# Loading expert weights as pairs of quarters in a hybrid decoder layer on one Trainium2 core

## The chip, the cores and the metric

The kernel is one program on 1 core of a Trainium2 chip. The metric is device time in microseconds: a median of 1078.09 us over 3 runs of the kernel before, which lie between 1076.62 and 1081.04. The engines are called PE (TensorE), DVE (VectorE), ACT (ScalarE), POOL (GpSimd) and SP (SyncE); SP only issues DMAs here.

## The reference

One decoder layer over 512 tokens of width 1024, all in f32. Two mixers run side by side (RWKV-7 and block-sparse attention), are merged by gates, and a mixture of experts follows. Only the last part matters here:

```python
# 4 groups x 8 experts = 32; each token takes the 2 best of its best group
xs = ht[tok]                                  # rows sorted by expert
hid = silu(ragged_dot(xs, w1, sizes)) * ragged_dot(xs, w3, sizes)   # w1, w3: (32, 1024, 512)
ys = ragged_dot(hid, w2, sizes) * weights                           # w2: (32, 512, 1024)
out = segment_sum(ys, tok, num_segments=T)
x = x + gate2 * out
```

Each of w1, w3 and w2 of an expert holds 2.097 MB; the 32 experts hold 201 MB.

## The kernel before, in words

The work ahead of the experts (projections, scan, attention, merge, routing) fills the time up to about 603 us and is not touched. The experts follow, one after another, `NEXP` = 32, `LAST` = 31, each with `SLOTS` = 64 rows; two experts are a pair, whose 128 rows are gathered by POOL and turned by PE (`do_rows`).

**On PE.** For expert e, `first_products(e)` waits until w1 and w3 of e have landed and makes the up products. The function `up` takes 8 slices k of the contraction; w1's result goes to bank 2 and w3's to bank 3, on two halves of the array at the same time. In the trace each slice shows as two steps, so an up product is 16 steps of the lines L2163 (w1) and L2164 (w3). Then `row_products(e)` multiplies two blocks of 128 tokens by the finished rows of an earlier pair (L2201, L2202), which scatters results to tokens; `second_product(e - 1)` makes the down product of the expert before (L2177, into bank 5), and `hidden_turned(e)` transposes the hidden rows (L2169). A call of `row_products` needs a `pair_hot` table from DVE and the pair's rows in two parts, high (ACT, L904) and low (DVE `rows_cut`, L1578). After the loop come `row_products(NEXP)`, `second_product(LAST)`, and the products of the last pair (L2277).

**On ACT and DVE.** ACT makes silu of bank 2 (L894) when `up_mm` counts e + 1 and copies the transposed hidden rows (L898). DVE multiplies them into `hid` (L1565), adds the row products into x (`add_products`, L1559) and empties bank 5 with the token's weight (`rows_out`, L1552), which counts `y_v`; PE waits for it before the next down product.

**On SP.** One queue issues all weights, in program order. There are `NSLOT` = 3 buffers for each of w1, w3 and w2, so expert e reuses the buffers of e - 3. `load_w13(e)` waits for `up_mm` >= e - 2, the finished up product of e - 3, then issues w1 (L469) and w3 (L480) whole, 2 MB each, a row of 4096 f32 in each partition. `load_w2(e - 1)` follows (L491), behind a wait for a down product. For experts 1 and 2 some loads go as quarters (`load_quarters`, L460), 1024 f32 in each partition. The last w2 goes in halves (L503). The w3 of expert 2 waits for the first gathers.

The transfers stand in the trace under the names of the memory they land in: w_ab, w_tok, w_ring and w_qkv are the expert buffers.

Of the kernel before, what the change touches and what calls it, by code (L numbers as in the profile page):

```python
# [19 lines left out]
KT = D // P  # L20
# [9 lines left out]
NEXP, GROUPS, EPG = 32, 4, 8  # L30
# [56 lines left out]
def hybrid_layer(nc, A, out):  # L87
# [5 lines left out]
    with ctx:  # L93
        def sem(name):
            return ctx.enter_context(nc.semaphore(name))
# [105 lines left out]
        NSLOT = 3  # L201
# [15 lines left out]
        W1_IN = [w_ab[:, :], w_tok[:, 1, :], w_ring[:, 4, :]]  # L217
        W3_IN = [w_tok[:, 0, :], w_ring[:, 1, :], w_qkv[:, :]]
        W2_IN = [w_ring[:, 2, :], w_ring[:, 3, :], w_ring[:, 0, :]]
# [34 lines left out]
        LAST_PAIR, LAST = NEXP // 2 - 1, NEXP - 1  # L254
# [36 lines left out]
            "ov_mm", "ov_half", "ov_hid", "ov_ht", "ov_hte", "ov_y", "ov_ys", "ov_out"))  # L291
        s_sum, s_final = [sem(f"s_sum{t}") for t in range(TT)], sem("s_final")
        hot_v, last_mm = sem("hot_v"), sem("last_mm")
        past, w2_last = sem("past"), sem("w2_last")
        s_lora_w, s_act_in = sem("s_lora_w"), sem("s_act_in")
        lora_mm, prep_mm, prep_a = sem("lora_mm"), sem("prep_mm"), sem("prep_a")
        scan_done, eprev_in = sem("scan_done"), sem("eprev_in")
        bonus_in, forms_done = sem("bonus_in"), sem("forms_done")
        turn_mm, turn_a, prep_done = sem("turn_mm"), sem("turn_a"), sem("prep_done")
        solve_mm, solve_v, solve_a = ([sem(f"{n}{k}") for k in range(NG)] for n in ("solve_mm", "solve_v", "solve_a"))  # L300
        chain_mm, chain_v, s_de2, out_y, out_a = sem("chain_mm"), sem("chain_v"), sem("s_de2"), sem("out_y"), sem("out_a")
        gn_mm, gn_v, gn_a = sem("gn_mm"), sem("gn_v"), sem("gn_a")

# [97 lines left out]
        def _(sp):  # L401
# [56 lines left out]
            def load_quarters(dst, src, landed):  # L458
                for q in range(4):
                    sp.dma_start(dst[:, 1024 * q:1024 * q + 1024], src[:, 1024 * q:1024 * q + 1024]).then_inc(landed, 16)  # L460

            def load_w13(e):
                c = e % NSLOT
                if e >= NSLOT:
                    sp.wait_ge(up_mm, e - NSLOT + 1)
                if e == 2:
                    load_quarters(W1_IN[c], w1_src[e], w1_in[c])
                else:
                    sp.dma_start(W1_IN[c], w1_src[e]).then_inc(w1_in[c], 16)  # L469
                if e == 1:  # L470
                    sp.wait_ge(out_mm, 2 * TT)
                elif e == 2:
                    load_w2(2)
                    for b in range(2):
                        sp.wait_ge(rows_in[b], 16)
                    sp.wait_ge(h2t_mm, KT)
                if e == 1:
                    load_quarters(W3_IN[c], w3_src[e], w3_in[c])
                else:
                    sp.dma_start(W3_IN[c], w3_src[e]).then_inc(w3_in[c], 16)  # L480

            def load_w2(e):
                c = e % NSLOT
                if e == 0:
                    sp.wait_ge(out_mm, TT)
                elif e >= NSLOT:
                    sp.wait_ge(w2_mm, e - NSLOT + 1)
                if e in (1, 2):
                    load_quarters(W2_IN[c], w2_src[e], w2_in[c])
                else:  # L490
                    sp.dma_start(W2_IN[c], w2_src[e]).then_inc(w2_in[c], 16)  # L491

            load_w13(0)
            load_w2(0)
            for e in range(1, NEXP):
                load_w13(e)
                if e == 1:
                    load_w2(1)
                elif e > NSLOT:
                    load_w2(e - 1)  # L500
            sp.wait_ge(w2_mm, LAST - NSLOT + 1)
            for half, landed in ((slice(0, 2048), w2_in[LAST % NSLOT]), (slice(2048, 4096), w2_last)):
                sp.dma_start(W2_IN[LAST % NSLOT][:, half], w2_src[LAST][:, half]).then_inc(landed, 16)  # L503

            n_over = sp.value_load(passes[0:1, 0:1], min_val=0, max_val=MAXOV)
            with sp.If(n_over > 0):
# [17 lines left out]
        MM_EVENTS = ["ab", "t0", "x"] + LEVELS + ["wu", "gh", "q"]  # L524
        V_EVENTS = ["me", "mo", "tt", "n0", "m0", "p1", "p2", "p3", "p4", "p5", "g", "q"]
        A_EVENTS = ["x", "nm1", "nm2", "nm3", "nm4", "m5", "wu", "h"]
        mm_at = lambda half, e: len(MM_EVENTS) * half + MM_EVENTS.index(e) + 1
        v_at = lambda half, e: len(V_EVENTS) * half + V_EVENTS.index(e) + 1
        a_at = lambda half, e: len(A_EVENTS) * half + A_EVENTS.index(e) + 1
# [16 lines left out]
        def _(act):  # L546
# [343 lines left out]

            turn_pair(0)
            for e in range(NEXP):
                act.wait_ge(up_mm, e + 1)
                act.activation(silu_a[:, :], bank[2][0:SLOTS, :], ACT.Silu).then_inc(silu_done, 1)  # L894
                if e % 2 and e < LAST:
                    turn_pair(e // 2 + 1)
                act.wait_ge(ht_mm, e + 1)
                act.activation(hidT[:, :, :].rearrange("p k n -> p (k n)"), bank[4][:, 0:4 * SLOTS], ACT.Copy).then_inc(ht_a, 1)  # L898
                if e and e % 2 == 0:
                    if e > 2:  # L900
                        act.wait_ge(prod_mm, TT * (e // 2 - 1))
                    for n in range(2):
                        act.wait_ge(y_v, 2 * (e - 1) + n + 1)
                        act.activation(rows_hi[:, 512 * n:512 * n + 512], pair_rows[:, 512 * n:512 * n + 512], ACT.Copy).then_inc(rows_cut_a, 1)  # L904
# [107 lines left out]
        def _(dve):  # L1012
# [542 lines left out]
            def add_products(e):  # L1555
                for q in (2 * e - 6, 2 * e - 5):
                    xx = x[:, q % TT, :].rearrange("p (a n) -> p a n", a=2)
                    dve.wait_ge(prod_mm, q + 1)
                    dve.tensor_tensor(xx, xx, product_banks(q)[:, :, :], ALU.add).then_inc(prod_v, 1)  # L1559

            def hidden(e):
                dve.wait_ge(silu_done, e + 1)
                if e:
                    dve.wait_ge(ht_mm, e)
                dve.tensor_tensor(hid[:, :], bank[3][SLOTS:P, :], silu_a[:, :], ALU.mult).then_inc(hid_v, 1)  # L1565
# [12 lines left out]
                    dve.tensor_tensor(rows_lo[:, c], pair_rows[:, c], rows_hi[:, c].bitcast(f32), ALU.subtract).then_inc(rows_cut_v, 1)  # L1578

            for e in range(NEXP):  # L1580
                hidden(e)
                if e == 0:
                    dve.wait_ge(slots_mm, 3)
                    rows_of(bank[7][0:SLOTS, :], NEXP, MAXOV, gather_v)
                    dve.tensor_copy(over_token, bank[7][0:SLOTS, 0:MAXOV])
                if e == 1:
                    seq(dve.memset(all_ones, 1.0))
                    seq(dve.tensor_tensor_scan(token_row, all_ones, all_ones, 0.0, ALU.mult, ALU.add))
                if e % 2:
                    pair_index(e // 2)  # L1590
                if e >= 3:
                    add_products(e)
                if e:
                    rows_out(e - 1)
                    if e % 2 == 0:
                        rows_cut(e // 2 - 1)
            add_products(NEXP)
            rows_out(LAST)

            n_over = dve.value_load(passes[0:1, 0:1], min_val=0, max_val=MAXOV)  # L1600
# [23 lines left out]
        def _(pe):  # L1624
# [533 lines left out]
            def up(c, b, ks=range(KT)):  # L2158

                w1, w3 = w13_view(W1_IN[c]), w13_view(W3_IN[c])  # L2160
                for k in ks:
                    rows = xT[:, k, SLOTS * b:SLOTS * b + SLOTS]
                    pe.matmul(bank[2][0:SLOTS, :], rows, w1[:, k, :], start=(k == 0), stop=(k == KT - 1))  # L2163
                    mm = pe.matmul(bank[3][SLOTS:P, :], rows, w3[:, k, :], start=(k == 0), stop=(k == KT - 1))  # L2164
                return mm
# [37 lines left out]
                    mm.then_inc(prod_mm, 1)  # L2203

            def first_products(e):
                c, turn = e % NSLOT, 16 * (e // NSLOT + 1)
                pe.wait_ge(xt_a, 2 * (e // 2) + (2 if e else 1))
                pe.wait_ge(w1_in[c], turn + (48 if c == 2 else 0))
                pe.wait_ge(w3_in[c], turn + (48 if c == 1 else 0))
                if e:  # L2210
                    pe.wait_ge(hid_v, e)
                if e == 0:
                    up(c, 0, range(0, KT // 2))
                    pe.wait_ge(xt_a, 2)
                up(c, e % 2, range(0 if e else KT // 2, KT)).then_inc(up_mm, 1)

            def hidden_turned(e):
                pe.wait_ge(hid_v, e + 1)
# [2 lines left out]
            def second_product(e):  # L2221
                c, turn = e % NSLOT, 16 * (e // NSLOT + 1)
                pe.wait_ge(ht_a, e + 1)
                pe.wait_ge(w2_in[c], turn + (48 if c else 0))
                if e:
                    pe.wait_ge(y_v, 2 * e)
                if e == LAST:
                    down(c, range(0, 2))
                    pe.wait_ge(w2_last, 16)
                down(c, range(2, 4) if e == LAST else range(4)).then_inc(w2_mm, 1)  # L2230

            do_rows(0)
            first_products(0)
# [3 lines left out]
            for e in range(1, NEXP):  # L2237
                first_products(e)
                if e % 2 and e < LAST:
                    do_rows(e // 2 + 1)  # L2240
                if e >= 3:
                    row_products(e)
                second_product(e - 1)
                hidden_turned(e)
            row_products(NEXP)
            second_product(LAST)

            n_over = pe.value_load(passes[0:1, 0:1], min_val=0, max_val=MAXOV)
# [64 lines left out]
```

## Time and profile before

| | |
|---|---|
| median of the timed runs | 1078.09 us |
| span of the profiled execution | 1074.4 us |
| time of the profiled execution beside its span | not listed |
| PE busy | 1016.6 us, 95% |
| DVE, ACT, POOL busy | 50%, 30%, 13% |
| queue of SP (q1) | 264.42 MB, 61.2% of 16 engines over the span |

Busy shares are means over the whole span, and the parts ahead of the experts have other limits than the experts have. A busy PE here means that a matmul was in the pipeline, not that it ran at its peak. The page cuts the span into 40 slices of some 27 us; the experts lie in slices 23 to 40.

### The profile page before, as it was taken

How to read it: one execution, taken by the hardware profiler on the slowest of the kernel's cores; microseconds unless marked ns; L12 is line 12 of the kernel's file. 1: busy time of each engine (PE TensorE's matmuls, PEld its weight loads, DVE VectorE, ACT ScalarE, POOL GpSimd, SP SyncE). 2: the span in 40 equal slices, each digit the busy share in tenths (PEclk: the TensorE clock that was granted, in tenths of full speed). 3: DMA queues.
4: the chain of work that ended last, by engine and by line, in shares of the span. 5: the costliest groups of instructions: out<-in, count | busy, mean ns of one | idle time of the engine just before them, and what ended most of it. 6: DMA issues, size and time to landing. Idle time of an engine off the chain costs nothing.

```text
span 1074.4 us, 19460 instructions
## 1 busy us (share of the span) xinstructions
PE 1016.6 (95%) x8572; PEld 661.9 (62%) x8572; DVE 534.8 (50%) x790; ACT 320.1 (30%) x552; POOL 140.5 (13%) x160
## 2 busy tenths in 40 slices
PE   5999999998998889999999899999999999999998
PEld 4777899998895668878788434444443434434343
DVE  4568851355537746575666424444333334333345
ACT  4467742043336861331333111111111111111110
POOL 0000000474963530000000100000000000000000
PEclk9999999999999999999999999999999999999999
DMA  9632021000004056466577799999999999999993
GB/s 362 241 118 93 26 79 42 2 15 5 4 5 157 8 176 239 153 220 231 184 305 273 288 419 428 426 427 427 426 426 427 426 427 427 426 429 425 428 425 128
DMA packets 46533, 273.27 MB, mean 254 GB/s; under 512 B 7360, under 2 KB 7504, under 8 KB 33008
## 3 DMA queue, kind: packets, MB, share of 16 engines
q1 hardware_dynamic: 43040, 264.42, 61.2%
q0 software_dynamic: 2400, 4.28, 1.1%
q10 hardware_dynamic: 1008, 3.31, 0.8%
q8 instruction: 68, 1.11, 0.4%
q14 instruction: 17, 0.14, 0.0%
HBM read 272.00 MB, written 4.19 MB: 257 GB/s over the span
## 4 chain that ended last, share of the span: by engine, by line
PE 73%; DMA 16%; DVE 4%; ACT 3%; issue 1%; POOL 1%; SPq 1%; DVEq 0%; POOLq 0%; ACTq 0%
PE banks L1676 29%; PE banks L2163 15%; DMA w_ring<-in_w 7%; PE banks L2177 7%; DMA w_qkv<-in_w 4%; DMA w_tok<-in_w 3%; PE banks L1832 2%; PE banks L2201 1%; PE banks L1834 1%; PE banks L1847 1%; DMA ring<-in_w_mix 1%; PE banks L2150 1%; PE banks L2169 1%; PE banks L2202 1%; ACT xT L889 1%
## 5 line engine op out<-in xcount | busy, mean ns | idle before, releaser
L1565 DVE TENSOR_TENSOR hid<-banks,silu_a 64x512 f32<-64x512 f32 x32 | 22.2, 693 | 212.9 <-ACT silu_a L894 212.9
L2177 PE MATMUL banks<-w_ring,hidT 128*64 128x512 f32 x512 | 116.9, 598 | 0.0
L2163 PE MATMUL banks<-w_tok,xT 128*64 128x512 f32 x176 | 79.3, 604 | 5.1 <-DMA w_ring<-in_w 5.1
L2163 PE MATMUL banks<-w_ab,xT 128*64 128x512 f32 x176 | 79.4, 605 | 3.5 <-DMA w_tok<-in_w 2.8
L1552 DVE SCALAR_TENSOR_TENSOR mod<-banks,row_weight,mod 64x512 f32<-64x512 f32 x64 | 47.9, 748 | 68.1 <-PE banks L2177 67.1
L894 ACT ACTIVATE silu_a<-banks 64x512 f32<-64x512 f32 x32 | 18.9, 592 | 209.4 <-PE banks L2164 209.4
L2164 PE MATMUL banks<-w_tok,xT 128*64 128x512 f32 x176 | 79.6, 606 | 0.0
L2164 PE MATMUL banks<-w_ring,xT 128*64 128x512 f32 x176 | 79.4, 605 | 0.0
L1559 DVE TENSOR_TENSOR x<-x,banks 128x1024 f32<-128x1024 f32 x60 | 71.8, 1219 | 8.7 <-PE banks L2202 8.3
L1676 PE MATMUL banks<-x_r,ring_r 128*128 128x512 f32 x192 | 75.4, 393 | 0.0
L2177 PEld LDWEIGHTS banks<-w_ring,hidT 128*64 128x64 f32 x512 | 34.0, 136 | 66.3 <-issue 66.1
L2163 PE MATMUL banks<-w_ring,xT 128*64 128x512 f32 x160 | 70.7, 595 | 4.1 <-DMA w_qkv<-in_w 4.1
L2164 PE MATMUL banks<-w_qkv,xT 128*64 128x512 f32 x160 | 70.8, 595 | 0.0
L1676 PE MATMUL banks<-ring_r,hT_r 128*128 128x256 f32 (+1 forms) x224 | 68.6, 329 | 2.0 <-DVE zr_r L1066 2.0
L989 POOL DMA_INDIRECT picked<-h_table,pair_slots x16 | 15.9, 994 | 363.8 <-PE banks L2150 355.3
L898 ACT ACTIVATE hidT<-banks 128x256 f32<-128x256 f32 x32 | 12.3, 384 | 170.4 <-PE banks L2169 170.4
L1676 PE MATMUL banks<-x_r,tokm_r 128*128 128x512 f32 x152 | 59.7, 392 | 0.0
L2201 PE MATMUL banks<-pairs_r 128*128 128x512 f32 x120 | 51.1, 426 | 4.6 <-ACT xT L889 4.6
L2163 PEld LDWEIGHTS banks<-w_tok,xT 128*64 128x64 f32 x176 | 23.6, 139 | 49.7 <-issue 49.3
L1359 DVE SCALAR_TENSOR_TENSOR mod<-ada_buf,small,mod 128x512 f32<-128x512 f32 x64 | 48.0, 750 | 11.9 <-DMA ada_buf<-in_w_ada 7.0
L2163 PEld LDWEIGHTS banks<-w_ab,xT 128*64 128x64 f32 x176 | 23.6, 139 | 47.8 <-issue 46.3
L730 ACT ACTIVATE ring<-banks 128x512 f32<-128x512 f32 (+1 forms) x64 | 33.0, 517 | 63.5 <-PE banks L1847 27.3
(383 smaller groups left out, 2309.0 us busy)
## 6 DMA issues: line engine op xcount, KB each, us to landing
w_ring<-in_w SPq DMA_DIRECT2D x48, 2048.0 KB, 31.9
w_tok<-in_w SPq DMA_DIRECT2D x22, 2048.0 KB, 29.8
w_ab<-in_w SPq DMA_DIRECT2D x11, 2048.0 KB, 26.8
w_qkv<-in_w SPq DMA_DIRECT2D x10, 2048.0 KB, 32.6
ada_buf<-in_w_ada SPq DMA_DIRECT2D x64, 256.0 KB, 3.4
w_ring<-in_w SPq DMA_DIRECT2D x16, 512.0 KB, 12.5
tokm<-in_w_gate SPq DMA_DIRECT2D x3, 2048.0 KB, 13.1
ring<-in_w_mix SPq DMA_DIRECT2D x5, 1024.0 KB, 4.9
```

The costliest lines, as they stand in the source:

```text
L730: act.activation(dst.rearrange("p h n -> p (h n)"), src, ACT.Copy).then_inc(solve_a[k], 1)
L894: act.activation(silu_a[:, :], bank[2][0:SLOTS, :], ACT.Silu).then_inc(silu_done, 1)
L1359: dve.scalar_tensor_tensor(mod[:, n, :], ada_buf[:, q % NADA, :], small[:, 8 + k:9 + k], mod[:, n, :], ALU.mult, ALU.add).then_inc(ada_use ...
L1552: dve.scalar_tensor_tensor(dst[:, 512 * n:512 * n + 512], bank[5][SLOTS * n:SLOTS * n + SLOTS, :], weight_of(e), gate2[:, n, :], ALU.mult, ...
L1559: dve.tensor_tensor(xx, xx, product_banks(q)[:, :, :], ALU.add).then_inc(prod_v, 1)
L1565: dve.tensor_tensor(hid[:, :], bank[3][SLOTS:P, :], silu_a[:, :], ALU.mult).then_inc(hid_v, 1)
L1676: mm = pe.matmul(dst, a[i][:, k, col_a], b[l][:, k, col_b], start=(k == 0 and n == 0), stop=(k == nk - 1 and n == 2))
L1832: mm = pe.matmul(b_[rows, at], tt_, inv, start=True, stop=True)
L2163: pe.matmul(bank[2][0:SLOTS, :], rows, w1[:, k, :], start=(k == 0), stop=(k == KT - 1))
L2164: mm = pe.matmul(bank[3][SLOTS:P, :], rows, w3[:, k, :], start=(k == 0), stop=(k == KT - 1))
L2177: mm = pe.matmul(bank[5][SLOTS * n:SLOTS * n + SLOTS, :], hidT[:, k, :], w2[:, k, 512 * n:512 * n + 512], start=(k == 0), stop=(k == 3))
L2201: pe.matmul(product_banks(q)[:, n, :], onto, rows_hi[:, 512 * n:512 * n + 512], start=True, stop=False)
```

## The change

w1 and w3 of experts 3 to 31 are loaded as four pairs of quarters. The load of a pair waits for the quarter of the up product of e - 3 that read this part, and PE waits for each pair by itself ahead of the steps that read it. `up_mm` counts quarters. w2 of expert 30 is loaded in halves and w2 of expert 31 in quarters, and the down product waits for each part. The row products of expert 31 move in behind the first quarter of its up product, and those that stood ahead of the last down product move in behind the third. DVE's order for the last expert is changed to match. The semaphores of the quarters are ones that earlier stages have done with, so waits count from a base.

```diff
+        w13_in = (solve_mm, solve_v, solve_a)
+        w2_part = ((w1_in[0], w1_in[2]), (w1_in[1], w3_in[0], w3_in[1], w3_in[2]))
...
+            def load_w13_parts(e):
+                c = e % NSLOT
+                for q in range(4):
+                    part = slice(1024 * q, 1024 * q + 1024)
+                    sp.wait_ge(up_mm, 4 * (e - NSLOT) + q + 1)
+                    sp.dma_start(W1_IN[c][:, part], w1_src[e][:, part]).then_inc(w13_in[c][q], 16)
+                    sp.dma_start(W3_IN[c][:, part], w3_src[e][:, part]).then_inc(w13_in[c][q], 16)
...
             load_w13(0)
             load_w2(0)
-            for e in range(1, NEXP):
-                load_w13(e)
-                if e == 1:
-                    load_w2(1)
-                elif e > NSLOT:
+            load_w13(1)
+            load_w2(1)
+            load_w13(2)
+            for e in range(NSLOT, NEXP):
+                load_w13_parts(e)
+                if NSLOT < e < LAST:
                     load_w2(e - 1)
-            sp.wait_ge(w2_mm, LAST - NSLOT + 1)
-            for half, landed in ((slice(0, 2048), w2_in[LAST % NSLOT]), (slice(2048, 4096), w2_last)):
-                sp.dma_start(W2_IN[LAST % NSLOT][:, half], w2_src[LAST][:, half]).then_inc(landed, 16)
+            for e in (LAST - 1, LAST):
+                sp.wait_ge(w2_mm, e - NSLOT + 1)
+                landed = w2_part[e - LAST + 1]
+                for q in range(len(landed)):
+                    part = slice(4096 // len(landed) * q, 4096 // len(landed) * (q + 1))
+                    sp.dma_start(W2_IN[e % NSLOT][:, part], w2_src[e][:, part]).then_inc(landed[q], 16)
...
@@ ACT @@
-                act.wait_ge(up_mm, e + 1)
+                act.wait_ge(up_mm, 4 * (e + 1))
...
@@ DVE @@
             for e in range(NEXP):
+                if e == LAST:
+                    pair_index(LAST_PAIR)
+                    add_products(LAST)
+                    add_products(NEXP)
+                    hidden(LAST)
+                    rows_out(LAST - 1)
+                    break
                 hidden(e)
...
-            add_products(NEXP)
             rows_out(LAST)
...
@@ PE, first_products @@
-                up(c, e % 2, range(0 if e else KT // 2, KT)).then_inc(up_mm, 1)
+                for q in range(4):
+                    if e >= NSLOT:
+                        pe.wait_ge(w13_in[c][q], W13_BASE[c] + 32 * (e // NSLOT))
+                    if e == 0 and q == 2:
+                        pe.wait_ge(xt_a, 2)
+                    up(c, e % 2, range(2 * q, 2 * q + 2)).then_inc(up_mm, 1)
+                    if e == LAST and q in (0, 2):
+                        row_products(LAST + q // 2)
...
@@ PE, second_product @@
-                down(c, range(2, 4) if e == LAST else range(4)).then_inc(w2_mm, 1)
+                pieces = len(w2_part[e - LAST + 1]) if e >= LAST - 1 else 1
+                for q in range(pieces):
+                    if e >= LAST - 1:
+                        pe.wait_ge(w2_part[e - LAST + 1][q], W2_PART_BASE[e - LAST + 1][q] + 16)
+                    mm = down(c, range(4 // pieces * q, 4 // pieces * (q + 1)))
+                mm.then_inc(w2_mm, 1)
...
-                if e >= 3:
+                if 3 <= e < LAST:
                     row_products(e)
...
-            row_products(NEXP)
             second_product(LAST)
```

## Rows read from the trace of the kernel before

**Rows 1.** The page: its head, part 1, and the row of GB/s.

```profile
span 1074.4 us, 19460 instructions
PE 1016.6 (95%) x8572; PEld 661.9 (62%) x8572; DVE 534.8 (50%) x790; ACT 320.1 (30%) x552; POOL 140.5 (13%) x160
...
GB/s 362 241 118 93 26 79 42 2 15 5 4 5 157 8 176 239 153 220 231 184 305 273 288 419 428 426 427 427 426 426 427 426 427 427 426 429 425 428 425 128
```

**Rows 2.** Stretches: from:to, length, busy of PE, PEld, DVE, ACT, POOL, PEclk, DMA share, GB/s.

```profile
605.00:610.00 5.00, 5.00 (x22) 1.65 (x20) 0.00 (x0) 0.19 (x1) 0.00 (x0) 0.80 0.88 366
610.00:615.00 5.00, 4.41 (x36) 2.48 (x34) 1.27 (x5) 0.97 (x2) 0.00 (x0) 1.00 0.37 92
...
625.00:630.00 5.00, 5.00 (x26) 1.90 (x24) 1.61 (x3) 0.39 (x1) 0.00 (x0) 1.00 0.98 400
...
650.00:1040.00 390.00, 374.75 (x1724) 157.48 (x1722) 146.04 (x174) 55.40 (x106) 10.85 (x11) 1.00 1.01 427
```

**Rows 3.** The chain that ended last, in order of time: start us, us, what.

```profile
728.76 1.11 PE banks L2150 x8
...
756.75 1.11 PE banks L2150 x8
...
932.51 1.10 PE banks L2150 x8
...
992.56 1.10 PE banks L2150 x8
...
1007.71 36.25 DMA w_ring<-in_w
1044.20 0.61 PE banks L2163
```

**Rows 4.** The timeline of SP's issues: start us, us, what.

```profile
573.29 11.11 SPq L460 DMA_DIRECT2D w_ring<-in_w  x16
...
612.28 0.33 SPq L469 DMA_DIRECT2D w_ab<-in_w  x1
```

**Rows 5.** The timeline of PE, expert 0's up product.

```profile
605.98 1.06 PE L2163 MATMUL banks<-w_ab,xT 128*64 128x512 f32 x1
...
608.21 0.59 PE L2163 MATMUL banks<-w_ab,xT 128*64 128x512 f32 x1
...
608.64 0.59 PE L2163 MATMUL banks<-w_ab,xT 128*64 128x512 f32 x1
```

**Rows 6.** Stretches with loads of 4 KB in each partition.

```profile
422.00:426.00 4.00, 4.00 (x20) 3.28 (x19) 2.14 (x3) 0.00 (x0) 0.00 (x0) 1.00 1.01 400
...
580.00:585.00 5.00, 5.00 (x35) 4.07 (x35) 1.24 (x7) 1.90 (x3) 0.20 (x1) 1.00 1.00 338
585.00:597.00 12.00, 12.00 (x100) 7.26 (x99) 8.56 (x40) 0.42 (x2) 3.38 (x4) 1.00 1.03 416
```

**Rows 7.** The timeline of PE and DVE from 1040 us on.

```profile
1042.45 1.53 DVE L1552 SCALAR_TENSOR_TENSOR mod<-banks,row_weight,mod 64x512 f32<-64x512 f32 x2 [1.94 <-PE banks L2177]
...
1044.01 1.36 DVE L1578 TENSOR_TENSOR pairs_r<-mod,pairs_r 128x512 fp32r<-128x512 f32 x2
1051.22 0.50 PE L2201 MATMUL banks<-pairs_r 128*128 128x512 f32 x1
...
1053.27 3.65 PE L2177 MATMUL banks<-w_ring,hidT 128*64 128x512 f32 x16
...
1056.97 1.52 DVE L1552 SCALAR_TENSOR_TENSOR mod<-banks,row_weight,mod 64x512 f32<-64x512 f32 x2 [1.54 <-PE banks L2177]
1057.47 0.50 PE L2201 MATMUL banks<-pairs_r 128*128 128x512 f32 x1
...
1059.51 3.65 PE L2177 MATMUL banks<-w_ring,hidT 128*64 128x512 f32 x16
1063.21 1.53 DVE L1552 SCALAR_TENSOR_TENSOR mod<-banks,row_weight,mod 64x512 f32<-64x512 f32 x2 [2.15 <-PE banks L2177]
```

**Rows 8.** The source line L460: engine, duration ns min/median/max, first and last start.

```profile
L460 SPq DMA_DIRECT2D w_ring<-in_w x16: 328/474/2651, 573.3 to 584.0; - x16
```

More of the change, by code:

```diff
@@ L293, in hybrid_layer @@
         hot_v, last_mm = sem("hot_v"), sem("last_mm")
-        past, w2_last = sem("past"), sem("w2_last")
+        past = sem("past")
         s_lora_w, s_act_in = sem("s_lora_w"), sem("s_act_in")
@@ L300, in hybrid_layer @@
         solve_mm, solve_v, solve_a = ([sem(f"{n}{k}") for k in range(NG)] for n in ("solve_mm", "solve_v", "solve_a"))
+        w13_in = (solve_mm, solve_v, solve_a)
+        w2_part = ((w1_in[0], w1_in[2]), (w1_in[1], w3_in[0], w3_in[1], w3_in[2]))
+        W2_PART_BASE = ((16, 64), (16, 16, 64, 16))
         chain_mm, chain_v, s_de2, out_y, out_a = sem("chain_mm"), sem("chain_v"), sem("s_de2"), sem("out_y"), sem("out_a")
@@ L460, in load_quarters @@
                     sp.dma_start(dst[:, 1024 * q:1024 * q + 1024], src[:, 1024 * q:1024 * q + 1024]).then_inc(landed, 16)
+            def load_w13_parts(e):
[5 more added lines that the diff above has]
+                    sp.dma_start(W3_IN[c][:, part], w3_src[e][:, part]).then_inc(w13_in[c][q], 16)
             def load_w13(e):
                 c = e % NSLOT
-                if e >= NSLOT:
-                    sp.wait_ge(up_mm, e - NSLOT + 1)
                 if e == 2:
@@ L526, in hybrid_layer @@
         A_EVENTS = ["x", "nm1", "nm2", "nm3", "nm4", "m5", "wu", "h"]
+        W13_BASE = tuple(2 * len(events) for events in (MM_EVENTS, V_EVENTS, A_EVENTS))
         mm_at = lambda half, e: len(MM_EVENTS) * half + MM_EVENTS.index(e) + 1
@@ L2205, in first_products @@
             def first_products(e):
-                c, turn = e % NSLOT, 16 * (e // NSLOT + 1)
+                c = e % NSLOT
                 pe.wait_ge(xt_a, 2 * (e // 2) + (2 if e else 1))
-                pe.wait_ge(w1_in[c], turn + (48 if c == 2 else 0))
-                pe.wait_ge(w3_in[c], turn + (48 if c == 1 else 0))
+                if e < NSLOT:
+                    pe.wait_ge(w1_in[c], 64 if c == 2 else 16)
+                    pe.wait_ge(w3_in[c], 64 if c == 1 else 16)
                 if e:
                     pe.wait_ge(hid_v, e)
-                if e == 0:
-                    up(c, 0, range(0, KT // 2))
-                    pe.wait_ge(xt_a, 2)
-                up(c, e % 2, range(0 if e else KT // 2, KT)).then_inc(up_mm, 1)
+                for q in range(4):
[6 more added lines that the diff above has]
+                        row_products(LAST + q // 2)
             def hidden_turned(e):
@@ L2223, in second_product @@
                 pe.wait_ge(ht_a, e + 1)
-                pe.wait_ge(w2_in[c], turn + (48 if c else 0))
+                if e < LAST - 1:
+                    pe.wait_ge(w2_in[c], turn + (48 if c else 0))
                 if e:
                     pe.wait_ge(y_v, 2 * e)
-                if e == LAST:
-                    down(c, range(0, 2))
-                    pe.wait_ge(w2_last, 16)
-                down(c, range(2, 4) if e == LAST else range(4)).then_inc(w2_mm, 1)
+                pieces = len(w2_part[e - LAST + 1]) if e >= LAST - 1 else 1
[4 more added lines that the diff above has]
+                mm.then_inc(w2_mm, 1)
             do_rows(0)
```

## The prediction

> **What bounds the kernel now.** I read the page first. TensorE is busy for 95% of the span, which invites the reading that it is the limit; but in the same page the row of GB/s stands at 425 to 429 from slice 25 to the last but one [rows 1]. A flat row like that is a saturated resource, so next I asked the table of stretches: from 650 to 1040 us the 16 DMA engines are at a share of 1.01 and move 427 GB/s [rows 2]. The chain of waits settles which of the two sets the pace. While weights that were fetched ahead last, TensorE sets it: the transposes of two neighbouring pairs of experts (L2150) start at 728.76 and 756.75, 28.0 us for two experts. Later they start at 932.51 and 992.56, 60.05 us for four, that is 30.0 for two, and the chain now runs through loads of w1 and w3 that take some 36 us from issue to landing [rows 3]. An expert's three matrices are 3 x 2.097 = 6.29 MB; two experts at 427 GB/s are 29.5 us, and the gathered rows are the rest. So from some 615 us to the end of loading the time is bytes over rate, TensorE has some 2 us to spare per pair, and three things can move the end: an idle stretch of the queue before 615 us, the rate, and what TensorE has left to do once the last weights are there.
>
> **Part 1, the idle stretch at the start.** Expert 3's w1 goes out at 612.28, when the whole of expert 0's up product is done [rows 4]; until then only w3 of expert 2 is on its way, released when the gathers were in. In the table of stretches this is a hole: 366 GB/s in 605 to 610, 92 in 610 to 615, and once more 400 in 625 to 630, against 427 [rows 2]. The new code issues expert 3's first pair of quarters when four steps of expert 0's up product are done. The fourth step starts at 605.98 and takes 1.06 [rows 5], so SP is released at some 607.0; a new load needs some 1.6 us to its first bytes (after the issue at 612.28, 610 to 615 holds 5 x 92 / 427 = 1.1 us of full rate, so data flowed from 613.9). So data flow from 608.6, and w3 of expert 2 still moves: 366 GB/s over 605 to 610 is full rate up to 609.3. Each further quarter of the up product takes 4 x 0.43 = 1.7 us [rows 5], and a pair of quarters, 1.05 MB, 2.5 us to move: the queue doesn't run dry again. Recovered are 5 us x (61 + 335 + 27) GB/s = 2.1 MB, or **5.0 us**. 600 to 605 stays idle, since w3 of expert 2 still waits for the gathers. Bounds: 0, if the hole only moves to the next wait in SP's order, and 5.0.
>
> **Part 2, the rate.** A quarter is a piece of 4 KB in each partition (1024 of 4096 f32) where the whole was 16 KB. 29 experts x 2 matrices x 2.097 MB = 121.6 MB go in this form; w2 stays whole up to expert 29. The trace has such loads: L460 issues 16 of 512 KB, of w1, w3 and w2, from 573.29 to 584.40 [rows 4]. In 585 to 597, when they alone fill the queue but for some rows written back, the rate is 416 GB/s at a share of 1.03: the engines are full, and slower. Another stretch with rows of 4 KB, the branch weights at 422 to 426, ran at 400 [rows 6]. At 427 the 121.6 MB take 284.8 us, at 416 292.3: **+7.5 us**. Bounds: 0 (the form costs nothing) and +19.2 (400). I take 416, since it is the row of the same kind of load, queued as deep.
> By the Trainium skill (DMA: Bandwidth & Descriptors, section on the iDMA fabric) a load stream alone with 4 KiB rows runs at 408.7 GB/s; this would make the term +12.7. The trace's own stretch is nearer to this kernel and lies above that; both say that the change pays for its pieces.
>
> **What the extra instructions cost.** SP issues 8 DMAs per expert for 2. The 16 of L460 took 11.1 us, 0.7 each [rows 4], so 5.6 us per expert out of 15: nothing, as SP has no other work; behind SP's waits stand only later weights, which are early by two experts. The gathers leave from POOL's queue and pass by. On TensorE the up product is now cut at three more places by a wait. Expert 0's up product is already cut by one (the two calls of `up`, with a wait for xt_a between), and the step after the cut, at 608.64, starts 0.43 after the one ahead of it [rows 5]: 0 as long as the data are there. If each cut cost 0.1 us, 0.3 per expert, the 1.0 us of slack per expert would hide it; above that it would show.
>
> **Part 3, the end.** Call L the landing of the last w3 (1007.71 + 36.25 = 1043.96, [rows 3]). Now: up product of 31, row products (2.05, 1051.22 to 1053.27), down product of 30 and transpose (4.20, to 1057.47), row products (2.04), down product of 31 (1059.51), whose end the DVE row at 1063.21 marks [rows 7]. That is L + 19.25, with TensorE at work all the way.
> After: expert 30's last quarter ends at L30 + 2.1 (0.24 from landing to the first step at 1044.20, then 1.71 and 0.18: the 16 steps up to 1051.22 took 7.02, that much over 16 x 0.427 [rows 3, 7]), then 2.05 and 4.20: L30 + 8.4. L is L30 + 15.0 (4.19 MB at 416, 2.10 at 427), so TensorE is ready for expert 31 at L - 6.6. First quarter to -4.9. The row products moved in behind it wait for VectorE's cut of the finished pair: it ended at 1044.01 + 1.36 = 1045.37, 2.9 after VectorE began the down product's rows at 1042.45; such rows begin 0.5 ahead of TensorE's being ready (1056.97 against 1057.47) [rows 7], so the cut ends at -6.6 - 0.5 + 2.9 = -4.2, a stall of 0.7 that is new. Row products to -2.1, quarters 2 and 3 to +1.3 (their data landed at -5.0 and -2.5), row products to +3.3, last quarter to +5.05, down product of 30, whose rows VectorE begins 3.70 later at +8.75, and transpose to +9.25. Now a cover is gone: the second row products used to fill the time in which VectorE empties the bank. It takes 1.52 [rows 7], so the down product of 31 starts at +10.3, after 1.0 us of idling, and 3.70 on, at +14.0, its rows begin. w2 of 31 lands at L + 9.8 plus 0.3 (4.19 MB), its last part is wanted at +12.9: hidden, also in halves and quarters. Gain 19.25 - 14.0 = **5.2 us**, bounds 0 (TensorE reaches expert 31 no earlier than it does now) and 7.0 (neither stall). After that nothing changes.
>
> **Sum.** -5.0 + 7.5 - 5.2 = -2.7 us on the profiled span of 1074.4, thus 1071.7. The profiled execution's own time isn't listed; the median of the timed runs, 1078.09, is 3.7 above the span, and I carry this over: **1075.4 us**, -0.25%. Two true gains are mostly eaten by the form of the loads.
>
> **Rivals.**
> A (forecast), the three terms as above, rate 412 to 419: 5.4 to 10.3 us for the form, 1073.3 to 1078.2. Chance 0.43.
> B, the form costs nothing: the row at 416 was held down by the writes and the gather beside it, its share of 1.03 not being idle time. Then -10.2: 1067.9. For it: TensorE only needs the data, and pieces of one row lie side by side. Against it: the three rows of such loads, in different company, all lie under 427 [rows 6]. Chance 0.20.
> C, slower: the queue of many small loads is held at issue and the engines are underfed. In 580 to 585 the rate fell to 338 at a share of 1.00, while SP hung 2.65 us on one issue of L460 [rows 6, 8]. Today 36 us of the queue are some 7 loads of 2 MB; the same 15 MB in quarters would be 28, so SP would stand at that limit always. If the whole stream goes at 400, the sum is -5.0 + 19.2 - 5.2 = +9.0, 1087.1; at the mean of 338 and 416 weighed by 5 and 12 us, 393, +14.4, 1092.5. It turns the sign where the form costs as much as the two gains give, 10.2 us, at 412 GB/s, and passes +0.5% at 405. By the figure of the Trainium skill above the time would be 1080.6. Against it: after 584 the same queue ran at full share. Chance 0.25.
> D, a gain that isn't had: the hole isn't closed, or TensorE, not the loads, sets the last experts' time, because cuts cost more than 0.3 us per expert. Then one of the 5 us goes: 1080.5. Chance 0.12.
>
> **Numbers.** A difference under 0.5% (5.4 us) can't be told from none here: the three runs differ by 4.4. Faster than 1072.7: B, and the upper edge of A with luck, 0.32. Slower than 1083.5: most of C, a little of D, 0.23. Between: 0.45. The range holds A, B and D and reaches into C: 1067 to 1087; A's own is 1072 to 1079.
>
> **What would show it.** GB/s in 605 to 615 near 420 confirms part 1. Between 650 and 1030 the rate of some 419 (a mean of 416 and 427 by bytes) confirms part 2; 427 is B, under 412 is C. The span from the last landing of w3 to the last L1552 should be 14 us for 19.25, with about 1 us of idling ahead of the last down product. SP's issues should lag behind the up products that release them. The forecast is wrong if L moves by more than 5 us in either direction from 1046.5.

## The result and the profile after

The changed kernel takes 1080.3 us (median of 11 runs, 1079.2 to 1083.0) for 1078.1 before (11 runs). The ratio is 1.0026 with a 95% interval of 1.0013 to 1.0038: slower by 2.8 us, where -2.7 us was forecast. The ratio is that of the mean times; one run before, of 1287 us, is not in it. The time lies inside the range, the sign is wrong. The span of the profiled execution went from 1074.4 to 1078.7, which is 4.3 us. The two profiled executions are single runs, so sums by the traces can be some 1.5 us off the ratio.

The page after: its head, part 1's first line, and the rows of SP's loads in part 6 (tile, issues, KB each, median us to landing).

```profile
span 1078.7 us, 19608 instructions
PE 1018.6 (94%) x8572; PEld 655.6 (61%) x8572; DVE 534.3 (50%) x790; ACT 320.1 (30%) x552; POOL 140.6 (13%) x160
...
GB/s 363 237 119 95 22 79 42 2 15 5 4 6 155 7 176 240 151 226 222 193 296 289 357 415 413 416 417 410 415 415 416 412 415 416 415 411 416 417 414 202
...
w_ring<-in_w SPq DMA_DIRECT2D x28, 2048.0 KB, 21.0
w_ring<-in_w SPq DMA_DIRECT2D x96, 512.0 KB, 18.7
```

The plateau that stood at 425 to 429 in [rows 1] now stands at 410 to 417, from slice 24 to slice 39. Most of the result is in this one row; TensorE's busy time hardly moved (1016.6 us before).

The same stretches as in [rows 2] and [rows 6], in the changed kernel (from:to, length, busy of PE, PEld, DVE, ACT, POOL, granted clock, DMA share, GB/s):

```profile
585.00:597.00 12.00, 12.00 (x100) 7.24 (x99) 8.46 (x43) 0.42 (x2) 2.46 (x4) 1.00 1.03 417
...
605.00:610.00 5.00, 5.00 (x18) 1.45 (x16) 0.00 (x0) 0.85 (x1) 0.19 (x1) 0.70 0.94 397
610.00:615.00 5.00, 4.41 (x34) 2.36 (x30) 1.26 (x5) 0.59 (x1) 0.00 (x0) 1.00 1.01 398
...
625.00:630.00 5.00, 5.00 (x28) 1.84 (x26) 2.24 (x4) 0.38 (x1) 0.00 (x0) 1.00 1.03 407
...
650.00:1040.00 390.00, 374.23 (x1715) 150.12 (x1712) 143.72 (x172) 55.30 (x106) 10.88 (x11) 1.00 1.02 414
```

The hole is gone: 610 to 615 reads 398 GB/s in place of 92. But the rate over the 390 us that matter is 414 in place of 427, at a share of 1.02, so the DMA engines didn't rest. The stretch from which the price was taken, 585 to 597, is as fast as before, at 417.

The end, on SP's, PE's and DVE's timelines. First the last load of w3 (its issue, and its time to landing from the view of its source line), then the work from up product 30 on:

```profile
1033.67 2.48 SPq L471 DMA_DIRECT2D w_ring<-in_w  x1
```

```profile
DMA to landing us min/median/max: 19.0/19.0/19.0
```

```profile
1039.36 0.50 PE L2221 MATMUL banks<-pairs_r 128*128 128x512 f32 x1
...
1042.49 3.65 PE L2197 MATMUL banks<-w_ring,hidT 128*64 128x512 f32 x16 [1.02 <-issue]
...
1046.69 0.64 PE L2183 MATMUL banks<-w_tok,xT 128*64 128x512 f32 x1
...
1049.21 0.47 PE L2221 MATMUL banks<-pairs_r 128*128 128x512 f32 x1 [0.57 <-issue]
...
1056.83 0.64 PE L2183 MATMUL banks<-w_tok,xT 128*64 128x512 f32 x1
...
1058.60 3.60 PE L2197 MATMUL banks<-w_ring,hidT 128*64 128x512 f32 x16
...
1062.25 1.53 DVE L1566 SCALAR_TENSOR_TENSOR mod<-banks,row_weight,mod 64x512 f32<-64x512 f32 x2 [2.12 <-PE banks L2197]
...
1063.88 3.65 PE L2197 MATMUL banks<-w_ring,hidT 128*64 128x512 f32 x16 [1.06 <-ACT hidT L912]
1067.58 1.53 DVE L1566 SCALAR_TENSOR_TENSOR mod<-banks,row_weight,mod 64x512 f32<-64x512 f32 x2 [3.79 <-PE banks L2197]
```

The last w3 lands at L = 1033.67 + 19.0 = 1052.6 (before: 1043.96, [rows 3]). The last rows begin at 1067.58, so at L + 14.9, where [rows 7] give L + 19.25. L came 8.7 us later, the end is 4.3 us shorter, and the difference is the 4.3 us by which the span grew.

### The profile page after: what moved, and what is told of

Same layout as the page of the kernel before. It is cut to its first block, busy times and chain, and to the rows that moved or that the text cites. A ratio compares the mean times of both kernels' runs of the same rounds, so it can differ in the third digit from the quotient of the medians.

```text
span 1078.7 us, 19608 instructions
## 1 busy us (share of the span) xinstructions
PE 1018.6 (94%) x8572; PEld 655.6 (61%) x8572; DVE 534.3 (50%) x790; ACT 320.1 (30%) x552; POOL 140.6 (13%) x160
## 3 DMA queue, kind: packets, MB, share of 16 engines
HBM read 272.00 MB, written 4.19 MB: 256 GB/s over the span
## 4 chain that ended last, share of the span: by engine, by line
PE 73%; DMA 13%; SPq 4%; DVE 4%; ACT 3%; issue 2%; POOL 1%; DVEq 0%; POOLq 0%; ACTq 0%
PE banks L1696 29%; PE banks L2183 14%; PE banks L2197 8%; DMA w_ring<-in_w 5%; DMA w_tok<-in_w 4%; PE banks L2221 2%; DMA w_qkv<-in_w 2%; PE banks L1852 2%; PE banks L1854 1%; PE banks L1867 1%; SPq L470 1%; PE banks L2222 1%; PE banks L2189 1%; DMA ring<-in_w_mix 1%; PE banks L2170 1%
## 5 line engine op out<-in xcount | busy, mean ns | idle before, releaser
L908 ACT ACTIVATE silu_a<-banks 64x512 f32<-64x512 f32 x32 | 18.9, 591 | 209.5 <-PE banks L2184 209.5
## 6 DMA issues: line engine op xcount, KB each, us to landing
w_tok<-in_w SPq DMA_DIRECT2D x80, 512.0 KB, 18.9
tokm<-in_w_gate SPq DMA_DIRECT2D x3, 2048.0 KB, 13.1
```

## The experiments

Twelve kernels ran, each against the kernel before on the same chip. Two theories stood at the start. Theory 1: a row of 4 KB in each partition is moved more slowly than one of 16 KB, byte for byte, and this eats two gains that are as real as forecast. Theory 2: it is the number of loads, or SP held at issue, that costs. The ratios:

| kernel | rows of w1, w3 in most experts | ratio to before | 95% interval |
|---|---|---|---|
| changed kernel | 4 KB | 1.0026 | 1.0013 to 1.0038 |
| form_stride | 4 KB | 1.0127 | 1.0103 to 1.0152 |
| count_only | 16 KB, 32 neighbouring partitions a load | 1.37 to 1.45 | none |
| spread | 16 KB, every 4th partition | 0.9990 | 0.9977 to 1.0003 |
| halves | 8 KB | 0.9969 | 0.9949 to 0.9989 |
| late_free | 4 KB | 1.0073 | 1.0055 to 1.0091 |
| wait_all | 4 KB | 1.0079 | 1.0059 to 1.0098 |
| no_move | 4 KB | 1.0019 | 1.0004 to 1.0034 |
| noend | 4 KB | 1.0033 | 1.0021 to 1.0044 |
| start_only | 16 KB | 0.9979 | 0.9962 to 0.9997 |
| both | 16 KB | 0.9971 | 0.9954 to 0.9987 |
| best | 16 KB | 0.9948 | 0.9929 to 0.9968 |
| best_h | 16 KB | 0.9934 | 0.9917 to 0.9952 |

### The form of the loads

**form_stride.** The kernel before, with the rows cut and each matrix in two loads (an excerpt):

```diff
+                sp.wait_ge(up_mm, 4 * (e - NSLOT) + 4)
+                for dst, src in ((W1_IN[c], w1_src[e]), (W3_IN[c], w3_src[e])):
+                    for h in range(2):
+                        of = lambda ap: ap.rearrange("p (a b n) -> p a b n", a=2, b=2)[:, :, h, :]
+                        sp.dma_start(of(dst), of(src)).then_inc(w13_in[c][0], 16)
```

> The kernel before with w1 and w3 of experts 3 to 31 in rows of 4 KB but few DMAs: each matrix in two DMAs of 1 MB, one for the even and one for the odd quarters, all released by the whole up product and waited for together. 4 DMAs an expert for 2 before and 8 in the changed kernel. Theory 1 (the row of 4 KB costs): 414 GB/s from 650 to 1000 us and +14 us, a ratio of 1.013. Theory 2 (the number of DMAs costs, each with its issue and completion): a third of the extra DMAs, so 422 GB/s and +4.7 us at most.

Measured: 1.0127, thus +13.7 us, and 415 GB/s:

```profile
650.00:1040.00 390.00, 364.77 (x1670) 154.77 (x1667) 142.13 (x170) 54.42 (x104) 10.89 (x11) 0.99 1.02 415
```

Half as many loads for w1 and w3 as in the changed kernel, and the same rate. A cost by the number of loads was to leave 422.

**count_only** and **spread.** The other half of the pair: the changed kernel's number of loads, but whole rows.

```diff
+                for q in range(4):
+                    for dst, src in ((W1_IN[c], w1_src[e]), (W3_IN[c], w3_src[e])):
+                        sp.dma_start(dst[32 * q:32 * q + 32, :], src[32 * q:32 * q + 32, :]).then_inc(w13_in[c][0], 16)   # count_only
+                        sp.dma_start(dst[q:P:4, :], src[q:P:4, :]).then_inc(w13_in[c][0], 16)                             # spread
```

> The kernel before with as many DMAs as the changed kernel, but whole rows: each of w1 and w3 of experts 3 to 31 in four DMAs of 32 partitions x 16 KB (512 KB each), released by the whole up product and waited for together. Theory 1 (the row of 4 KB costs): 427 GB/s, no change within 1 us. Theory 2 (the number of DMAs costs, or SP held at issue underfeeds the engines): 414 GB/s and +14 us.

Measured: 1478 to 1567 us, with a median of 1540. Neither theory had this: the stretch from 650 to 1040 runs at 229 GB/s, at a share of 1.01.

```profile
650.00:1040.00 390.00, 214.31 (x846) 85.61 (x842) 73.36 (x88) 27.62 (x53) 5.94 (x6) 0.75 1.01 229
```

The first such loads, with nothing else in the queue, ran at 210 to 211 GB/s in 615 to 625. The run changed two things, the number of loads and the partitions that one load reaches. The next one kept the number and spread the partitions.

> The kernel before with as many DMAs as the changed kernel and whole rows of 16 KB: each of w1 and w3 of experts 3 to 31 in four DMAs of 512 KB, and now each takes every fourth partition (0, 4, 8, ...), so that a DMA reaches over the whole memory. The run with 32 neighbouring partitions had packets of 1248 ns for 614, so it tested the placing and not the number. Theory 1 (rows of 4 KB cost, the number of DMAs doesn't): 427 GB/s and no change within 1.5 us. Theory 2 (the number costs): 414 GB/s and +14 us. If the rate is again near 229 it isn't the neighbourhood of the partitions that halves it.

Measured: 0.9990 (the interval holds 1), and

```profile
650.00:1040.00 390.00, 373.36 (x1717) 156.27 (x1714) 144.22 (x172) 55.30 (x106) 10.88 (x11) 1.00 1.01 427
```

Eight loads an expert for w1 and w3 with rows of 16 KB cost nothing, if each reaches over all partitions. Theory 2's first half falls. In count_only it was the placing.

**halves.** The changed kernel with `n = 2` pieces in place of 4, rows of 8 KB.

> The changed kernel with pairs of halves in place of pairs of quarters for experts 3 to 31: rows of 8 KB, 4 DMAs an expert. Theory 1 with a cost for each packet (16 KB took 615 ns, 8 KB 313, 4 KB 161 to 162): w1 and w3 at 420 GB/s, +4.7 us for the form; the hole closes nearly as far, -3.5; the end -3.5: together -2.3 us against the kernel before, a ratio of 0.998, and 422 GB/s from 650 on. Rival (any cut of the rows costs alike, since SP is then held at issue): 414 GB/s and a ratio of 1.003 as the changed kernel.

Measured: 0.9969, 3.3 us faster than before, and 422 GB/s:

```profile
650.00:1040.00 390.00, 377.62 (x1730) 153.64 (x1728) 147.09 (x175) 55.36 (x106) 10.89 (x11) 1.00 1.01 422
```

Was SP held at issue? It was, in both. Here are rows of the view of the source line that issues w3, for the loads into w_tok: the changed kernel, then halves (duration of one issue, ns, min/median/max).

```profile
L471 SPq DMA_DIRECT2D w_tok<-in_w x40: 432/1080/5831, 607.8 to 1018.7; - x40
```

```profile
L473 SPq DMA_DIRECT2D w_tok<-in_w x20: 433/1981/6292, 607.5 to 1000.5; - x20
```

An issue of these takes 1.1 us in the median in the one and 2.0 in the other, and halves still move 422. This alone doesn't settle it: halves have half as many issues, and from 650 to 1020 us SP spends, by the records of the traces, 252 us in issues there and 347 in the changed kernel. What settles it is that where nothing holds SP the price of the row is the same: in start_only (below) expert 3's quarters are issued in 0.33 to 0.45 us each, and 610 to 620, which they all but fill, runs at 408.

```profile
610.00:620.00 10.00, 9.41 (x58) 3.86 (x53) 1.27 (x5) 0.97 (x2) 0.00 (x0) 1.00 1.01 408
```

So Theory 2's second half falls too. The stretches from 650 on are a mix: for each expert 4.19 MB of w1 and w3 (a part of 0.653) beside 2.23 MB of w2 and gathered rows (0.347), which are taken to go at 427. From 414.5 GB/s for the mix (414 in the changed kernel, 415 in form_stride) follow 0.653 / (1/414.5 - 0.347/427) = 408 GB/s for rows of 4 KB; in the same way 422.5 (422 up to 1040, 423 up to 1030) gives 420 for rows of 8 KB. The packets, of which one carries one row, say the same without that assumption: in the median they take 614 to 615 ns for 16 KB, 313 for 8 KB and 161 for 4 KB, and 16 engines at one packet each move 427, 419 and 407 GB/s. The 121.6 MB cost 13.1 us more in the one form and 4.7 in the other.

### The two gains, each undone

**late_free.** The pairs are released by the whole up product again.

```diff
-                    sp.wait_ge(up_mm, 4 * (e - NSLOT) + q + 1)
+                    sp.wait_ge(up_mm, 4 * (e - NSLOT) + 4)
```

> The changed kernel with one thing undone: the pairs of quarters are released only by the whole up product of e - 3, as before. Theory (the early release closes the hole at 610 to 615 and is worth 3.8 us, what the windows from 605 to 630 us of the changed kernel recovered): 90 to 190 GB/s again in 610 to 615, and 3.8 us slower than the changed kernel, a ratio to the kernel before of 1.006. Rival (TensorE paces the experts up to 820 us, so a hole at 610 costs nothing): 1.003.

Measured: 1.0073, 5.1 us slower than the changed kernel (1.0073 - 1.0026; by the two intervals 1.8 to 8.4), with the hole back:

```profile
610.00:615.00 5.00, 4.41 (x36) 2.50 (x34) 1.27 (x5) 0.97 (x2) 0.00 (x0) 1.00 0.41 127
```

In its trace L is 1037.43 + 18.9 = 1056.4, 3.7 us later than in the changed kernel, and the last rows begin 14.9 us after it, as there. So the early release acts on L alone, and closing the hole is what it does.

**wait_all.** TensorE waits for all four pairs ahead of the first step (`PIECES[e]` is 4 for every expert here).

```diff
-                    if e >= NSLOT:
-                        pe.wait_ge(w13_in[c][q], W13_BASE[c] + 32 * (e // NSLOT))
+                    for p in range(PIECES[e] if e >= NSLOT and q == 0 else 0):
+                        pe.wait_ge(w13_in[c][p], ...)
```

> The changed kernel with one thing undone: TensorE waits for all four pairs of quarters of an expert ahead of the first step of its up product; the loads and their release are those of the changed kernel. Theory (the gain at the end comes from TensorE being at the last quarter when it lands): from the landing of the last w3 to the last rows 19 us as before, for 14.9 in the changed kernel, so 4 us slower than it, a ratio of 1.006. Rival (the end is set by the last w2, however the up products wait): 1.003.

Measured: 1.0079, 5.7 us slower than the changed kernel (by the two intervals 2.3 to 9.2). In its trace, which is that of its slowest run (1090.6 us, median 1085.9), the last w3 lands at 1055.6 (1036.69 + 18.9) and the last rows begin at

```profile
1077.57 1.53 DVE L1568 SCALAR_TENSOR_TENSOR mod<-banks,row_weight,mod 64x512 f32<-64x512 f32 x2 [3.79 <-PE banks L2199]
```

which is L + 22.0, more than the 19 expected. The moved products' stall ahead of the last down product comes on top with 1.06 us. The rest is TensorE's clock. TensorE stood still 1.80 us for the last w3, and then its steps take up to 1.06 us in place of 0.59:

```profile
1055.69 0.61 PE L2185 MATMUL banks<-w_tok,xT 128*64 128x512 f32 x1 [1.80 <-DMA w_ring<-in_w]
...
1057.28 1.06 PE L2185 MATMUL banks<-w_tok,xT 128*64 128x512 f32 x1
```

```profile
1055.00:1060.00 5.00, 4.31 (x12) 1.94 (x13) 1.63 (x3) 0.51 (x1) 0.00 (x0) 0.67 1.00 407
```

The granted clock is 0.67 in these 5 us, so for most of them it stood at the lower of its two levels (1.2 GHz in place of 2.4). A quarter and the row products behind it end at 1061.20, which is 1.7 us later than at full clock. So this run shows that the early start of the up product is worth something, but it overstates how much: of the difference to the changed kernel in the traces, L + 22.0 for L + 14.9, the clock alone is 1.7 us.

**no_move.** `row_products(LAST)` behind the whole up product and `row_products(NEXP)` ahead of the last down product, DVE's order with them, as before the change.

> The changed kernel with the row products of expert 31 and the last ones at their old places (behind the whole up product, and ahead of the last down product). Theory (in the changed kernel TensorE stood still 1.0 us behind the last transpose and 0.6 ahead of the moved products; at the old places the products fill the first, but the down product of 30 starts later): no change against the changed kernel within 1 us, a ratio to the kernel before of 1.003. Rival (the move is what makes the end short): 2 to 4 us slower than the changed kernel, 1.005 to 1.006.

Measured: 1.0019 (1.0004 to 1.0034), not to be told from the changed kernel's 1.0026. The last w3 landed at 1032.57 + 18.9 = 1051.5 and the last rows begin at

```profile
1065.35 1.53 DVE L1568 SCALAR_TENSOR_TENSOR mod<-banks,row_weight,mod 64x512 f32<-64x512 f32 x2 [2.16 <-PE banks L2193]
```

that is L + 13.9, for 14.9 with the products moved. The move buys nothing that can be seen, and by the trace it costs the 1.0 us for which TensorE stands still at 1063.

**noend.** As no_move, and w2 of expert 30 whole, that of 31 in halves.

> The changed kernel with row products at their old places (as in the run with only that) and also w2 of expert 30 whole and that of 31 in halves, as before. Theory (no part of w2 is waited for in the changed kernel's end): no change against the run with only the row products put back, a ratio of 1.002. Rival (the parts of w2 pay): 1 to 2 us slower than that, 1.004.

Measured: 1.0033. Against no_move that is +1.5 us, but the intervals overlap, so the times alone leave it open. The trace shows one wait that no_move hasn't:

```profile
1055.82 3.65 PE L2194 MATMUL banks<-w_ring,hidT 128*64 128x512 f32 x16 [0.97 <-issue]
```

The down product of expert 30 waits 0.97 us for the whole w2 of 30, which lands at 1034.43 + 21.3 = 1055.7, and the last rows begin at L + 14.9 for 13.9 in no_move. So the halves of this w2 bring 1.0 us. That of 31 is never waited for: it lands at 1060.6, and its down product begins at 1062.1.

### Cuts only where they pay

These kernels take `PIECES[e]` = 4, 2 or 1 for each expert; the release and the waits follow it.

**start_only**: 4 for expert 3, 1 for the others; the end as before.

> Only expert 3 is loaded as four pairs of quarters, released by the quarters of expert 0's up product; experts 4 to 31 are loaded whole, and the end is as before (row products at their old places, w2 of 30 whole, w2 of 31 in halves). Theory 1 (the pieces cost in proportion to their bytes in rows of 4 KB, 407 GB/s for 427): the hole at 610 to 615 us closes for 5.0 us, the form costs 0.5 us for one expert: -4.5 us, a ratio of 0.996, and 427 GB/s from 650 on. Rival (the hole is hidden anyway, since the experts' first half is paced by TensorE): no change, 0 us.

Measured: 0.9979, -2.3 us for -4.5, half of the gain. The trace says where the other half went:

```profile
610.00:615.00 5.00, 4.41 (x36) 2.42 (x33) 1.27 (x5) 0.97 (x2) 0.00 (x0) 1.00 1.01 409
615.00:620.00 5.00, 5.00 (x24) 1.44 (x20) 0.00 (x0) 0.00 (x0) 0.00 (x0) 1.00 1.02 408
620.00:625.00 5.00, 5.00 (x29) 2.34 (x27) 3.09 (x5) 1.68 (x3) 0.99 (x1) 1.00 0.88 298
```

The hole moved on to 620 to 625, where the next whole load waits for the next whole up product. The prediction had this as the lower bound of its first term ("the hole only moves to the next wait"); cutting all experts had avoided it.

**both**: 4 for 3 and 27 to 31, with the changed kernel's end.

> The changed kernel with quarters only where they can gain: w1 and w3 of expert 3 and of experts 27 to 31 in pairs of quarters, those of 4 to 26 whole; w2 parts and moved row products as in the changed kernel. Theory 1: -5.0 for the hole, +2.9 for six experts in rows of 4 KB, -4.1 for the end: -6.2 us, a ratio of 0.994. Rival (the end gives nothing, as TensorE hasn't caught up with the loads): -2.1 us.

Measured: 0.9971, -3.1 us for -6.2. The hole moved again (179 GB/s in 620 to 625 in its trace), so L is 1045.4, 1.5 us later than before. The end gave nearly what was expected: the last rows begin at L + 15.7, 3.6 us for 4.1.

**best**: 4 for 3, 4, 29, 30 and 31, 2 for 5.

> The changed kernel with cut loads only where they pay: pairs of quarters for experts 3, 4, 29, 30 and 31, halves for 5, whole for all others. With expert 3 alone cut, the hole came back at 620 to 625 us (298 GB/s), since expert 4's whole load waits for the whole up product of expert 1; cutting 4 and 5 as well should close it: -4.0 us. The form costs 0.5 us for an expert in quarters, 0.2 in halves, +2.6 together. The end gives -4.1. Together -5.5 us, a ratio of 0.995. Rival (the end gives nothing here, as TensorE comes from whole loads and is late for three experts): -1.4 us, 0.999.

Measured: 0.9948, -5.6 us. The number is the one forecast, the account isn't: in the trace (of the slowest of its six runs) L is 1024.15 + 19.3 = 1043.4 and the last rows begin 18.6 us after it, so the end gave 0.7 us for 4.1. Without it the terms come to some -2. Where the rest was won wasn't found, and the hit is luck. The end needs more experts cut: TensorE begins the up product of 31 only 2.3 us ahead of L here (1041.11), with five experts cut in both it was 5.2 (1040.20).

**best_h**: 4 for 3 and 4, 2 for 5 and for 27 to 31, row products at their old places.

```diff
+        PIECES = [1, 1, 1, 4, 4, 2, 1, ..., 1, 2, 2, 2, 2, 2]   # experts 0 to 31
```

> Pairs of quarters for experts 3 and 4, halves for 5 and for 27 to 31, whole for all others, w2 in parts, row products at their old places. Theory: the hole -4.0, the form +1.9 (0.5 for an expert in quarters, 0.16 in halves), the end -4.2 with TensorE in time, since it gains some 1.2 us an expert over five experts: -6.3 us, a ratio of 0.994. Rival (TensorE is still late at the end, as with three experts cut): 0.995 to 0.997.

Measured: 0.9934 (0.9917 to 0.9952), 1070.0 us, the lowest ratio of all, though its interval overlaps with that of best, and 7.1 us under the kernel before. Its long stretch and its end:

```profile
650.00:1040.00 390.00, 379.52 (x1750) 156.48 (x1748) 148.85 (x179) 56.89 (x109) 10.87 (x11) 1.00 1.01 426
```

```profile
1057.71 1.53 DVE L1568 SCALAR_TENSOR_TENSOR mod<-banks,row_weight,mod 64x512 f32<-64x512 f32 x2 [2.15 <-PE banks L2193]
```

The last w3 landed at 1010.60 + 31.5 = 1042.1, so the rows begin at L + 15.6, and L itself is 1.9 us earlier than before.

## Why the prediction was wrong, step by step

**What bounds the kernel: right.** From 650 us on the time is bytes over rate: at a rate 3% lower L came 8.7 us later, even with the hole closed. The recorded sign that part 2 would be known by the rate of 650 to 1030 was the right one to watch.

**Part 1, the hole: right**, -5.0 forecast, 5.1 us by late_free. The windows of the changed kernel over 605 to 630 read 405 GB/s for 340 before, 1.6 MB or 3.8 us; late_free's intervals hold both.

**Part 2, the rate: the step that failed.** The term was +7.5 us at 416 GB/s; the runs showed 408 and +13.1. These 5.6 us are nearly the whole distance between -2.7 forecast and +2.8 measured. The mechanism was right, the size came from one stretch of 12 us, and the sum turns its sign at 412. The rows to either side of it, 400 and 338, were kept as ends of the range, and rival A was drawn down to 412 only. The stretch 585 to 597 reads 417 in the changed kernel as well, so the row was no slip: in this stretch rows of 4 KB do run faster than beside the experts' work. Packets of 4096 B took 159 ns in the median there and 161 from 650 on (means 160 and 163), by the records of the same trace. And 416 wasn't the rate of these loads alone: 0.26 of the 4.97 MB moved in 585 to 597 in the kernel before are rows written back by another queue, at a share of 1.03. Why the packets take longer beside the experts' work was not settled. The figure of the Trainium skill that the prediction weighed (DMA: Bandwidth & Descriptors, section on the iDMA fabric), 408.7 GB/s for a stream with 4 KiB rows, agrees with the 408 that three runs give, and the time that it gave, 1080.6, is within 0.3 us of the one that was measured, 1080.3. The prediction preferred the shorter and nearer sample; for a load that goes on for 440 us a rate of a long stream was the better likeness.

**Extra instructions: right on TensorE**, whose steps follow each other at 0.43 us where the data are there, over a cut too (in up product 31 of the changed kernel the last step of the second quarter begins at 1052.55 and the first of the third at 1052.98). On SP the statement was right for a reason that wasn't given: SP was held, 1.1 us an issue, and was still ahead of what the engines moved (19 us from issue to landing, 36 before).

**Part 3, the end: size nearly right**, -5.2 forecast, 4.3 us by the traces. (The 5.7 us of wait_all hold more than this, see there.) The two new stalls were forecast at 0.7 and 1.0 and stand in the trace at 0.57 and 1.06. The row puts the second down to ACT, but ACT's copy was done at 1063.24; VectorE's emptying of the bank, which was forecast as the cause, ends at 1062.25 + 1.53 = 1063.78, just ahead of 1063.88. One wait was missed. At 1042.49 the down product of 29 begins after 1.02 us of idling, since w2 of 29 lands only then (1021.75 + 20.7 = 1042.4, about 5 us after w3 of 30). Once TensorE follows w1 and w3 closely, the w2 that is queued behind them is the next to be late, and this takes 1.0 us from the lead with which TensorE reaches expert 31 (5.9 us ahead of L, for 6.6 forecast). And the moved row products, which the prediction let stand as part of the gain, aren't one (no_move), while the halves of w2 of 30, which it gave no price, bring 1.0 us (noend).

**The rivals.** The measured time lies between A's upper end, 1078.2, and C's 1087.1. C had the sign, but its mechanism, engines underfed while SP is held, is refuted: the share is 1.02 from 650 on, and quarters that nothing holds run at 408. B and D fell: the form costs, and both gains were had; that D's number, 1080.5, is close is chance. C's sum for 400 GB/s also speaks of the whole stream, but its 19.2 us is the price of the 121.6 MB alone.

**The signs named.** L was to be within 5 us of 1046.5 and is 1052.6: by its own rule the forecast is wrong there. The rate in 605 to 615 was to be near 420 and is 397 and 398 (408 and 418 in no_move), lower than forecast but no hole. The sign for the rate mixed two things: 412 is where the rate of the form turns the sum, but 650 to 1030 is a stream with w2 in it, and there the same point is 1 / (0.653/412 + 0.347/427) = 417 GB/s. The 414 read there is under it, so the row says slower, which "under 412 is C" hides. The last rows 14 us after L (14.9), the idling of 1 us and SP's lag came as named.

## What to carry to other kernels

When the loads are the bound, write down the rate that the kernel runs at in bytes of each row size, and price any finer cut over all the bytes that it touches. Here a rate 4.5% lower over 2 x 2.097 MB x 29 experts was worth 13 us, more than both gains of the cut together. Cut finely only where an early release or an early start is on the path (the first loads after an idle queue, the last few before the end), no finer than needed, and for long enough ahead of the end that the engine can gain the time. A hole closed in one wait of a queue opens again at the next, until the queue has enough ahead of it.

## What the runs showed of the hardware

- Loads of 32 neighbouring partitions with rows of 16 KB moved 229 GB/s beside w2 in whole loads, and 210 alone, at a share of 1.01 to 1.03; the same number of loads of the same size, each over every fourth partition, moved 427 beside w2. The engines were as busy with half the bytes.
- Rate by row length for loads over 128 partitions, all at a share of 1.01 to 1.02: 427 (16 KB), 420 (8 KB, worked out), 408 (4 KB, worked out, and as read in 610 to 620 of start_only).
- In wait_all TensorE's granted clock read 0.67 in 1055 to 1060, just after TensorE had waited 1.80 us for a load; its steps took up to 1.06 us in place of 0.59, and this cost 1.7 us.
- SP was held at issues with 19 us from issue to landing in rows of 4 KB, and with 31 in the halves of best_h, while 36 us in whole rows held nothing. No run shows that it slowed the transfers.
